# RWKV chunk recurrence: two gate tiles taken from between its steps and put behind the retention mixer

## The diff under test

`CHAIN_GATES` goes from 2 to 0. The products of gate tiles 4 and 5 no longer stand between the steps of the recurrence, and ScalarE no longer copies two tiles there. The two groups further back are sized from the same constant: the TensorE group behind the retention mixer becomes `EARLY_GATES - RWKV_GATES - CHAIN_GATES - 3` = 7 tiles where it was 5, and ScalarE's matching group becomes 5 where it was 3 (two more are copied just ahead of it, as before). The tiles keep their order, so that tile 4 is now the one ahead of the retention mixer. The number of gate tiles and all other work stay the same.

```diff
-CHAIN_GATES = 2
+CHAIN_GATES = 0
...
                 mm(bank(6, 512), nothing, const[:, 0:512], start=True, stop=False, skip_group_check=True)
-                open_banks(7, 0)
                 for c in range(NCH):
...
-                    gate_products(2, (7, 0))
                     e.wait_ge(S("dve_pm"), c + 1)
                     for h, pr, ch, n, v in heads:
                         m = mm(ps[on, 4, v], xx[on, tt, 1, h, :], pm[on, v], start=True, stop=True)
                     m.then_inc(S("pe_u"), 1)
-                    gate_products(CHAIN_GATES * KT // NCH - 2, (7, 0))
                     e.wait_ge(S("dve_u"), c + 1)
...
                 m.then_inc(S("pe_y"), 1)
-                close_banks(7, 0)
...
                 act(bv[:, :, :].rearrange("p a b -> p (a b)"), bank(2, 512), ACT.Copy).then_inc(S("act_step"), 1)
-                gate_tiles(CHAIN_GATES, (7, 0))
                 e.wait_ge(S("pe_y"), 1)
```

## The computation

```python
def hybrid_layer(x, st, pos0, P, l):
    xn = rms_norm(x, P['ln1_g'][l])
    proj = (xn @ P['w_in'][l]).astype(jnp.float32)
    y_a, ... = rwkv7_mixer(proj[..., :o1], ...)      # 256 prompt tokens, one after the other
    y_b, ... = hgrn2_mixer(proj[..., o1:o2], ...)
    y_c, ... = retention_mixer(proj[..., o2:o3], ...)
    y_d, ... = mlstm_mixer(proj[..., o3:o4], ...)
    gates = jax.nn.sigmoid(proj[..., o4:]).reshape(B, T, N_MIX, D_MODEL)
    ...
    merged = jnp.sum(gates * branch, axis=2)
    x = x + merged @ P['w_out'][l]
    x = x + peer_ffn(rms_norm(x, ...), ...)
```

## Baseline

| what | before |
|---|---|
| time, median of 3 runs (lowest, highest) | 2407.88 us (2403.45, 2415.37) |
| the profiled execution: its own time / span | 2414.42 us / 2412.2 us |
| TensorE busy over the span, mean granted clock | 83%, 0.922 |
| all gate products, L555: TensorE records, busy | 1024, 252.0 us |
| chunk recurrence, 231.5 to 249.0 us (first layer): TensorE busy, granted clock | 17.12 of 17.50 us, 1.00 |
| same, 1421.8 to 1439.3 us (second layer) | 17.15 of 17.50 us, 1.00 |
| stretch before the recurrence, 205.0 to 231.3 us: TensorE busy, granted clock | 24.61 of 26.30 us, 0.94 |
| group of five gate tiles in the chain of waits, first layer / second layer | 19.80 us / 18.11 us |

### One profiled run, no edit

One profiled execution on the slowest core, in us unless ns is written; L12 is line 12 of the kernel. 1 busy time (PEld: TensorE's weight loads), 2 busy tenths in 40 slices (PEclk: granted clock), 3 DMA queues, 4 the chain that ended last, 5 costly groups with the idle time before them and its releaser, 6 DMA issues.

```text
span 2412.2 us, 25391 instructions
## 1 busy us (share of the span) xinstructions
PE 1998.4 (83%) x7872; PEld 1184.9 (49%) x7872; DVE 1416.0 (59%) x3556; ACT 583.7 (24%) x1556; POOL 648.7 (27%) x668
## 2 busy tenths in 40 slices
PE   5999989897778777778879998898968878787876
PEld 4777677663333333333367776777523333233323
DVE  1325364348878777775513443642688786877754
ACT  0221222022222222222212203220332222222221
POOL 0400000014444434444203000000334444344530
PEclk9999999998988999989989999999988989898998
DMA  5330133439999999999753201443799999999994
GB/s 230 123 106 2 74 118 119 176 149 410 396 421 418 414 421 417 407 416 410 315 184 121 89 29 47 150 139 124 277 418 402 421 411 417 421 419 410 414 421 181
DMA packets 101906, 665.60 MB, mean 276 GB/s; under 512 B 20224, under 2 KB 21792, under 8 KB 21792
## 3 DMA queue, kind: packets, MB, share of 16 engines
q0 software_dynamic: 76032, 553.68, 55.8%
q1 hardware_dynamic: 24352, 109.92, 12.8%
q10 hardware_dynamic: 1408, 0.66, 0.1%
HBM read 657.64 MB, written 6.58 MB: 275 GB/s over the span
## 4 chain that ended last, share of the span: by engine, by line
PE 49%; DMA 25%; DVE 15%; issue 6%; ACT 3%; POOL 1%; another core or an unknown queue 1%; SPq 0%; DVEq 0%; POOLq 0%; ACTq 0%
DMA arena<-in_uv,arena 24%; PE ps L877 17%; PE ps L496 9%; PE ps L555 6%; PE ps L843 3%; PE ps L827 3%; PE ps L813 2%; DVE ring L1715 1%; PE ps L478 1%; ACT arena L1152 1%; PE ps L748 1%; POOL arena L1241 1%; PE ps L505 1%; DVE arena L1645 1%
## 5 line engine op out<-in xcount | busy, mean ns | idle before, releaser
L877 PE MATMUL ps<-ring,arena 128*128 128x512 f32 x1056 | 560.9, 686 | 225.6 <-ACT arena L1152 225.5
L877 PE MATMUL ps<-arena 128*128 128x512 f32 x1056 | 488.7, 603 | 48.6 <-ACT arena L1152 48.2
L877 PEld LDWEIGHTS ps<-ring,arena 128*128 128x128 f32 x1056 | 224.7, 220 | 559.4 <-ACT arena L1152 321.5
L1715 DVE SCALAR_TENSOR_TENSOR arena<-arena 128x1024 f32<-128x1024 f32 x264 | 323.5, 1225 | 224.5 <-DMA arena<-in_uv,arena 219.3
L1241 POOL DMA_INDIRECT ring<-in_uv,arena x264 | 296.5, 1123 | 472.9 <-PE ps L877 430.7
L1715 DVE SCALAR_TENSOR_TENSOR ring<-ring,arena 128x1024 f32<-128x1024 f32 x264 | 322.7, 1222 | 124.0 <-DMA ring<-in_uv,arena 91.0
L877 PEld LDWEIGHTS ps<-arena 128*128 128x128 f32 x1056 | 191.5, 189 | 338.5 <-issue 193.8
L1241 POOL DMA_INDIRECT arena<-in_uv,arena x264 | 272.2, 1031 | 248.0 <-PE ps L877 195.6
L1150 ACT ACTIVATE arena<-arena 128x1 f32<-128x1 f32 x528 | 107.1, 203 | 911.3 <-DVE ring L1715 486.8
L555 PE MATMUL ps<-xn,ring 128*128 128x264 f32 x1024 | 252.0, 406 | 14.8 <-ACTq L1101 9.3
L496 PE MATMUL ps<-xn,ring 128*128 128x264 f32 x1024 | 237.3, 392 | 12.1 <-remote 12.1
(11 more groups left out here) (391 smaller groups left out, 1835.6 us busy)
## 6 DMA issues: line engine op xcount, KB each, us to landing
ring<-in_w SPq DMA_DIRECT2D x88, 1024.0 KB, 4.9
ring<-in_uv,arena POOLq DMA_INDIRECT x264
arena<-in_uv,arena POOLq DMA_INDIRECT x264
st<-in_st SPq DMA_DIRECT2D x2, 2048.0 KB
out_st<-st SPq DMA_DIRECT2D x2, 2048.0 KB
const<-in_const SPq DMA_DIRECT2D x1, 2859.0 KB, 11.2
arena<-in_keys SPq DMA_DIRECT2D x2, 1024.0 KB, 11.6
x<-in_x SPq DMA_DIRECT2D x1, 1056.0 KB, 4.9
```

The costliest lines, as they stand in the source:

```text
L877: m = mm(bank(2 * tt + half, 512), dg[:, k, :], row(k)[:, D + 512 * half:D + 512 * half + 512], start=False, stop=False, skip_group_check= ...
L1715: stt(u, u, 1.0, xtok[:, tt, :], ALU.mult, ALU.mult, accum_out=hid[:, k:k + 1]).then_inc(S("dve_hid"), 1)
```

## A guess before measuring

The prediction took a ring of TensorE and VectorE steps to bound the recurrence, and TensorE the stretch behind the mixer. 15.1 us added less 8.8 saved, about 6.5 us more, gave 2414 us, range 2406 to 2423.

## On the chip

About level: a run takes 0.45% more time than it did.

The changed kernel took 2421.06 us (median of 5 runs, 2416.77 to 2423.11); the kernel before took 2409.06 us in the runs beside it (5 runs, 2403.45 to 2415.37). The ratio is 1.0045, 95% interval 1.0023 to 1.0066: slower by 12 us in the medians, 11 us by the ratio. The time lies within the predicted range (2406 to 2423), 7 us above the predicted 2414; the rise itself is nearly twice the 6.5 us that was predicted (15.1 less 8.8, which is 6.3 to the digit).

A forecast was written before the change was run, and what follows sets the result against it.

The forecast's parts named there:

- the 6.5 us that was predicted: Whole kernel: 15.1 us added behind the mixer less 8.8 us saved in the recurrence, about 6.5 us more.
- the two gate tiles that moved behind the retention mixer: Behind the retention mixer: two more tiles lengthen the stretch by 7.9 us in the first layer, 7.2 in the second.
- This step of the prediction: Behind the retention mixer: TensorE sets the end of the stretch, VectorE idling 12.0 us, so two tiles cost full length.
- The gain in the recurrence: Recurrence: gate products outlast VectorE's steps by 0.64 and 0.56 us; removal saves about 1.1 us per chunk, 8.8 in all.
- The rival: Refilling the recurrence with two products per place loses its 8.8 us gain again: about 2430 us; no chance given.
- this clock effect: Recurrence: idle TensorE may get a lower granted clock than 1.00, lengthening small products; no size given.
- The counter-case: Behind the emptier recurrence: higher granted clock speeds large products, gaining over 6.5 us; about 2402 us, no separate chance.

## Looking back

### Why the prediction was right

**The main cause is the two gate tiles that moved behind the retention mixer.** There TensorE alone sets the pace, so each layer became longer by their full length, more than the emptied recurrence gave back. The prediction put this at 7.9 and 7.2 us for the two layers, 15.1 us in all. By the traces the group of tiles, up to the products that follow it, went from 20.52 to 27.65 us in the first layer and from 18.83 to 27.64 us in the second, 15.9 us in all. A kernel with TensorE's load in the recurrence restored by products of no use, and the tiles left behind the mixer, took 0.52% (12.5 us) more than the kernel before; and leaving 14 products (of two tiles' 16) out of that group in each layer of the changed kernel shortened it by 7.4 us a layer. This step of the prediction was right: TensorE's products pace that stretch. Of the 7.4 us, 1.7 are the clock, which was 1.00 in that group and 0.94 in the changed kernel.

The size for the two layers together was right, that of each layer was not: 7.1 us came in the first, where 7.9 was reckoned, and 8.8 in the second, where 7.2 was. At a granted clock of 1.00 two tiles cost 7.1 us (seven took 25.23 us in the chain of the second layer with two products of no use in each wait, five took 18.11 us before the change). What differs from that is a dip of the clock inside the group, 1.7 us each time, in the first layer before the change and in both layers after it. The prediction did not reckon with it, and that the sum came so near is partly luck.

**The gain in the recurrence was reckoned as 8.8 us, and that term was mis-sized.** The prediction read two waits of about 0.6 us per chunk off the trace, the time by which the gate products outlast VectorE's steps, and took 1.1 us per chunk for eight chunks. In the first chunk after the change that is what came: 3.24 us instead of 4.41. From the second chunk on the granted clock stood at 0.50 instead of 1.00, the chunks of the first layer took 4.0 to 4.5 us, and the recurrence won 1.5 and 1.6 us in the two layers, 3.2 us in all instead of 8.8. The lower clock lasted into the rotation products behind it (3.83 and 3.09 us in the two layers instead of 2.06), and the stretch behind the recurrence grew by 2.7 us in the two layers. What was left of 8.8 us is 0.4.

**The clock is shown as the cause of that, not only argued.** With one product of no use back at each of the two places in a chunk, the recurrence ran at 1.00 throughout and took 14.0 us per layer, against 16.0 in the changed kernel without it and 17.6 before: more work for TensorE, less time. The kernel took 2415.18 us, against 2421.06. In the traces the clock fell to 0.50 in all four recurrences without fill (two layers of the changed kernel, two of the kernel with the cut tiles) and stayed at 1.00 in all six with fill. With two such products at each place the recurrence was at 17.6 us again, and the kernel took 2422.60 us, the same as the changed kernel within the spread of its runs. The rival, that the emptied recurrence had won 8.8 us and would lose them again when it was filled, asked for 2430 us.

The prediction named this clock effect and gave it no size: it said that it "would lengthen its small products and take back part of the saving". It took back nearly all of it, which is the main reason why the time came out at 2421 and not at 2414 us; the range of 2406 to 2423 us held. The sum then reads: 15.9 us for the tiles, less 0.4 for the recurrence and what follows it, less 1.4 us that the mLSTM stretch of the first layer took less (its clock was 0.84 before and 1.00 after), 14.1 us by the chains of the two traces against 12 us in the medians (the two profiled executions as a whole are 8.7 us apart, for reasons outside the changed stretches that stay open).

The counter-case, a higher clock for the large products behind the emptier recurrence, did not come: those products ran at a mean granted clock of 0.94 in both layers after the change, against 0.91 and 1.00 before.

### What to carry to other kernels

Independent products that fill TensorE's waits in a serial chain cost the chain only the part that outlasts the other engine's step; taken out, they come back at full length wherever TensorE is the bound, so price the place where they land first. Products in such waits can also hold the clock: when the trace has a chain of small products at a granted clock of 1.00 thanks to its fill, reckon the chain without it at the lower level too, with everything that follows until the clock is back. The length of the fill matters: here one product per wait (0.64 us on the chain, beside VectorE's steps of 0.42 and 0.48 us) took 3.52 us per chunk, two took 4.41 us, and none took 3.24 us while the clock was at 1.00 and 4.0 to 4.5 us once it had fallen. The second product in a wait hid nothing: two together held the chain for 1.09 us, so the second cost 0.45 us, what a product costs in the group behind the mixer (25.23 us for 56). An estimate from these numbers: one tile of useful products in each recurrence instead of two would take 3.6 us a layer off the recurrence and add 3.6 us behind the mixer, which is no gain over the kernel before; no run here tried it.

### What the runs showed of the hardware

- The clock fell with short idle times only. In the changed kernel TensorE's idle times in the first chunk were about 0.5 us each (0.43 and 0.51 us in the timeline), the clock was at 1.00 until the second chunk, and then at 0.50 for about 17 us in the first layer and 14 us in the second; it rose again some 5 us and 2 us into the dense rotation and gate products that follow. The Trainium skill, "TensorE: Matmul & The Clock Gate", section "HAM oscillation", tells of such a fall in a loop whose products wait several us for a DMA between groups. The trace agrees that waits of TensorE bring the fall, but not that they have to be so long: here it came with waits on VectorE of about 0.5 us each.
- The same products on two levels: the eight records of the 64 x 64 products at L671 took 0.68 us at 1.00 and 1.11 us at 0.50; the eight of the rotation products (128 x 128 by 264 columns) took 2.06 us at 1.00 and 3.83 us at 0.50.
- Shorter dips come and go between traces and between layers of one trace. The group of gate tiles ran at 0.91 in the first layer and at 1.00 in the second before the change, at 0.94 in both layers after it, and at 1.00 in both with fillers in the recurrence, although it has the same products after the change as with the fillers: 26.92 us against 25.23 us. With two of its tiles cut, and no fillers, it ran at 1.00 as well, and the dip came behind it. What sets these dips is left open.
